# Softmax factors applied after the AV product, and the samples' key and output loads in another order

**Profiler page.** One profiled execution on the slowest core, in us unless ns is written; L12 is line 12 of the kernel. 1 busy time (PEld: TensorE's weight loads), 2 busy tenths in 40 slices (PEclk: granted clock), 3 DMA queues, 4 the chain that ended last, 5 costly groups with the idle time before them and its releaser, 6 DMA issues.

```text
span 2902.4 us, 42303 instructions
## 1 busy us (share of the span) xinstructions
PE 2530.6 (87%) x15731; PEld 2228.7 (77%) x15731; DVE 1358.6 (47%) x2746; ACT 687.7 (24%) x1187; POOL 678.2 (23%) x515
## 2 busy tenths in 40 slices
PE   3968999996867788979969895879899999999996
PEld 3968889995756676857756663879898888889894
DVE  5036999995466666123334445321612222222226
ACT  3024221112234444112223333110311110101011
POOL 5211222221100000100011010221544343434333
PEclk9979999998999999989989996889899999999999
DMA  5142331323211110245644435241111111111101
GB/s 197 54 106 56 95 106 42 120 89 81 87 56 38 36 43 24 70 157 175 181 140 155 139 124 187 80 163 50 44 44 44 43 43 43 40 35 42 43 29 62
DMA packets 174266, 244.03 MB, mean 84 GB/s; under 512 B 44401, under 2 KB 150034, under 8 KB 164754
## 3 DMA queue, kind: packets, MB, share of 16 engines
q1 hardware_dynamic: 140498, 204.03, 21.9%
q10 hardware_dynamic: 33600, 37.80, 3.8%
HBM read 180.00 MB, written 59.08 MB: 82 GB/s over the span
## 4 chain that ended last, share of the span: by engine, by line
PE 53%; DVE 22%; issue 8%; ACT 4%; SPq 4%; DMA 4%; DVEq 3%; POOL 2%; ACTq 0%; POOLq 0%; PEldq 0%
DVE masks L1738 7%; PE ps L1256 4%; PE ps L1255 4%; PE ps L1257 4%; PE ps L1277 4%; PE ps L1276 4%; PE ps L1275 4%; DVE maskS L1738 3%; PE ps L787 2%; PE ps L788 2%; PE ps L789 2%; PE ps L865 2%; PE ps L866 2%; PE ps L867 2%; PE ps L974 2%
## 5 line engine op out<-in xcount | busy, mean ns | idle before, releaser
L417 POOL TENSOR_TENSOR pool_go<-pool_go 128x1 f32<-128x1 f32 x73 | 16.2, 222 | 1985.6 <-PE ps L867 930.1
L2134 DVE TENSOR_TENSOR res<-res,ps 128x512 f32<-128x512 f32 (+1 forms) x270 | 184.6, 686 | 516.7 <-PE ps L1277 516.7
L422 POOL TENSOR_TENSOR w_lo<-raw,w_hi 128x512 fp32r<-128x512 f32 x292 | 378.0, 1326 | 10.5
L865 PE MATMUL ps<-xt_hi,w_hi 128*128 128x368 f32 x768 | 260.6, 339 | 5.6 <-ACT kT L1366 5.3
L1255 PE MATMUL ps<-xt_hi,w_hi 128*128 128x368 f32 x768 | 253.7, 330 | 4.0 <-SPq L374 4.0
L866 PE MATMUL ps<-xt_lo,w_hi 128*128 128x368 f32 x768 | 255.4, 333 | 0.0
L867 PE MATMUL ps<-xt_hi,w_lo 128*128 128x368 f32 x768 | 254.4, 331 | 0.0
L1256 PE MATMUL ps<-xt_lo,w_hi 128*128 128x368 f32 x768 | 254.2, 331 | 0.0
L1257 PE MATMUL ps<-xt_hi,w_lo 128*128 128x368 f32 x768 | 253.7, 330 | 0.0
L1275 PE MATMUL ps<-w_hi,a_hi 128*128 128x512 f32 (+1 forms) x576 | 227.0, 394 | 8.5 <-DVE res L2134 8.5
L1277 PE MATMUL ps<-w_lo,a_hi 128*128 128x512 f32 (+1 forms) x576 | 227.0, 394 | 0.0
(11 more groups left out here) (296 smaller groups left out, 5924.1 us busy)
## 6 DMA issues: line engine op xcount, KB each, us to landing
raw<-w_stream SPq DMA_DIRECT2D x73, 1024.0 KB, 5.0
kpg<-cache_k SPq DMA_DIRECT2D x128, 128.0 KB, 2.2
qT_d<-kT ACTq DMA_DIRECT2D x48, 184.0 KB, 1.9
gate_d<-kT ACTq DMA_DIRECT2D x48, 184.0 KB, 1.9
gst<-gate_d SPq DMA_DIRECT2D x16, 552.0 KB, 5.2
gvog_d<-kT ACTq DMA_DIRECT2D x64, 128.0 KB, 1.9
qraw<-qT_d SPq DMA_DIRECT2D x64, 128.0 KB, 2.9
vpg<-cache_v ACTq DMA_DIRECT2D x64, 128.0 KB, 2.7
```

Of the source, the lines that this page charges most:

```text
L422: last = pool.tensor_tensor(w_lo[:, s, part], raw[:, s, part], w_hi[:, s, part].bitcast(F32), ALU.subtract)
L865: pe.matmul(out, hi, xt_hi[:, k, cols], start=k == 0, stop=False)
```

**Old kernel.**

| what | us |
|---|---|
| median of 3 runs | 2904.61 (2902.66 to 2908.83) |
| the profiled execution's own time | 2904.36 |
| its span in the profile | 2902.4 |
| TensorE busy | 2530.6 (87%) |
| VectorE busy | 1358.6 (47%) |
| ScalarE busy | 687.7 (24%) |

**Task.**

```python
s = jnp.einsum('bqngd,bqknd->bqngk', qg, k_sel).astype(jnp.float32) * hd ** -0.5
s = jnp.where(valid[:, :, None, None, :], s, -jnp.inf)
p = jax.nn.softmax(s, axis=-1).astype(v_sel.dtype)
return jnp.einsum('bqngk,bqknd->bqngd', p, v_sel).reshape(B, Q, H * hd)
```

**Patch.** In the prompt's attention `normalise` goes away. The transposes now take the exponentials as they are, and wait for `exp_ok` instead of `p_ok`. For each pair of heads, `reciprocals` makes two diagonal matrices with one over the row sums; `av` multiplies a matrix of ones by them, which puts the factors of the pair, spread over the rows of the output, into PSUM; and `o_out` copies these to SBUF and multiplies the output by them. VectorE's steps stand in another order (`masked_max` ahead of `o_out` and `reciprocals`, `q_split` last), and ScalarE's `q_split` stands after `exp`.

In the samples' attention, a sample's `load_k(4 * b + 5)` is issued ahead of its two groups of value pages; `load_att(1)` to `load_att(3)` are issued ahead of the load of a weight unit; and VectorE evacuates the first two groups of keys before it has built `qblk` and `esel`.

```diff
--- before.py
+++ after.py
@@ -270,12 +270,15 @@
                     ("low_m", [P, 8], I32), ("take", [P, 8], I32), ("cnt", [P, 8]), ("need", [P, 8]))
                 qraw2, qh2, ql2, ptx = region(
                     ("qraw2", [P, 2, G, P]), ("qh2", [P, 2, G, P], F32R), ("ql2", [P, 2, G, P], F32R), ("ptx", [P, P]))
-            kS, pP, ptb, oT = region(
-                ("kS", [P, NKV, 1056], F32R), ("pP", [P, 2, 1056]), ("ptb", [P, 2, 9 * P]), ("oT", [P, 2, P]))
+            kS, pP, ptb, oT, diag0 = region(
+                ("kS", [P, NKV, 1056], F32R), ("pP", [P, 2, 1044]), ("ptb", [P, 2, 9 * P]), ("oT", [P, 2, P]),
+                ("diag0", [P, P]))
             kt, kpg2, vpg, vnew, ptS = region(
                 ("kt", [P, 2, 2, 512]), ("kpg2", [P, 4, 256]), ("vpg", [P, 4, 4, 256]), ("vnew", [DS, 2, 256]),
                 ("ptS", [P, 2, 512]))
             kpg = [kpg01[:, 0, :, :], kpg01[:, 1, :, :], kpg2[:, :, :]]
+            diag = [diag0[:, :], tri[:, :]]
+            ones = winat[:, 0:8, :].rearrange("p t h -> p (t h)")
             qs = ptb[:, 1, 2 * P:6 * P].rearrange("p (j g t) -> p j g t", j=2, g=G)
             ax = [kT3[:, 3, 0:TP], axk[:, 0:TP], axq[:, 0, 0:TP], axq[:, 1, 0:TP]]
         gq, gk, kd, zz, bb, a1T, reset, gv, gvs, s0, sx, kem, qdm, at, ken, wa2, ba, dec, bd64, ostg, gst = region(
@@ -634,7 +637,7 @@
                         u += 1
 
 
-            sp.wait_ge(pv_ok, NH * 8)
+            sp.wait_ge(pv_ok, NH * 16)
             sp.wait_ge(mx_ok, NH * 8)
             for j in range(2):
                 for n2 in range(2):
@@ -670,16 +673,19 @@
                 if b >= 2:
                     sp.wait_ge(d_o, b - 1)
                 sp.dma_start(vnew[:, b % 2, :], vs_d[DS * b:DS * b + DS, :]).then_inc(vn_in[b % 2], 16)
+                if b + 1 < DB:
+                    load_k(4 * b + 5)
                 for grp in range(2, 4):
                     if b >= 1:
                         sp.wait_ge(s_done, 4 * (b - 1) + grp + 1)
                     load_pages(sp, vpg[:, grp, :, :], cache_v, b, grp, vg_in[grp])
                 if b + 1 < DB:
-                    load_k(4 * b + 5)
                     load_k(4 * b + 6)
+            sp.wait_ge(d_qk, DB)
+            for c in range(1, 4):
+                load_att(c)
             load_units(U_PA + 3, U_PA + 4)
-            sp.wait_ge(d_qk, DB)
-            for c in range(1, KC):
+            for c in range(4, KC):
                 load_att(c)
             barrier(sp, 4)
 
@@ -965,7 +971,7 @@
                 i = hh // NH
                 r = rows_of(i)
                 if j == 0:
-                    pe.wait_ge(p_ok, hh + 1)
+                    pe.wait_ge(exp_ok, hh + 1)
                 before = batches_before(hh, j % 2) + j // 2
                 if before:
                     pe.wait_ge(pt_a if j == 1 else pt_v, before)
@@ -994,6 +1000,10 @@
                                         probs_t(hh + half, m)[:, 0:r], start=m == 0, stop=final)
                         if final:
                             ins.then_inc(pv_ok, 1)
+                pe.wait_ge(p_ok, p + 1)
+                for half in range(2):
+                    pe.matmul(ps[HD * half:HD * half + HD, 6, 2 * P:2 * P + r], ones[:r, :], diag[half][:r, 0:r],
+                              start=True, stop=True).then_inc(pv_ok, 1)
 
             for f in range(F_EARLY, F_START):
                 fill(f)
@@ -1455,8 +1465,6 @@
             f = F_START
             for hh in range(NH * NT):
                 i = hh // NH
-                if hh % G == G - 2 and (hh + 2) // G + 1 < NKV * NT:
-                    q_split((hh + 2) // G + 1)
                 if batches_of(i) > 1:
                     size = min(4, i + 2 - 4)
                     act.wait_ge(pt_tr, tr_before(hh) + 2)
@@ -1466,6 +1474,8 @@
                 if f < fills_by(hh):
                     fill_out(f)
                     f += 1
+                if hh % G == G - 2 and (hh + 2) // G + 1 < NKV * NT:
+                    q_split((hh + 2) // G + 1)
             barrier(act, 3)
 
 
@@ -1805,6 +1815,7 @@
                                   ALU.subtract).then_inc(c_ks_ok, 1)
 
             dve.memset(ps[:, 4, 0:P], 0.0)
+            dve.memset(ones, 1.0)
             dve.wait_ge(misc_out, 16 * 6)
             dve.memset(vnat[HD:P, 8, :], 0.0)
             dve.drain()
@@ -1841,44 +1852,69 @@
                 else:
                     dve.tensor_copy(probs_t(hh, 0)[:, 0:META], ps[:, 4, 0:META]).then_inc(pt_v, 1)
 
-            def normalise(hh):
-                i, m = hh // NH, hh % NH
+            def reciprocals(p):
+
+                i, m = p // 8, 2 * p % NH
                 r = rows_of(i)
-                inv = small[:r, 12 + m % 2:13 + m % 2]
-                part = pP[:r, hh % 2, 0:keys_of(i)[0]]
-                dve.wait_ge(exp_ok, hh + 1)
-                dve.reciprocal(inv, rsum[:r, m:m + 1])
+                dve.wait_ge(exp_ok, 2 * p + 2)
+                dve.reciprocal(small[:r, 12:14], rsum[:r, m:m + 2])
                 dve.drain()
-                dve.tensor_scalar(part, part, inv, None, ALU.mult).then_inc(p_ok, 1)
+                for half in range(2):
+                    last = dve.tensor_scalar(diag[half][:r, 0:r], ident[:r, 0:r], small[:r, 12 + half:13 + half],
+                                             None, ALU.mult)
+                last.then_inc(p_ok, 1)
 
             def o_out(p):
                 r = rows_of(p // 8)
                 if p >= 2:
                     dve.wait_ge(att_out[p % 2], 16 * (p // 2))
-                dve.wait_ge(pv_ok, 2 * p + 2)
-                dve.tensor_copy(oT[:, p % 2, 0:r], ps[:, 6, P * (p % 2):P * (p % 2) + r]).then_inc(o_ev, 1)
+                dve.wait_ge(pv_ok, 4 * p + 4)
+                dve.tensor_copy(oT[:, p % 2, 0:r], ps[:, 6, 2 * P:2 * P + r])
+                dve.drain()
+                dve.tensor_tensor(oT[:, p % 2, 0:r], ps[:, 6, P * (p % 2):P * (p % 2) + r], oT[:, p % 2, 0:r],
+                                  ALU.mult).then_inc(o_ev, 1)
 
             q_split(0)
             q_split(1)
             masked_max(0)
             masked_max(1)
-            normalise(0)
             for hh in range(NH * NT):
-                if hh % G == G - 2 and (hh + 2) // G + 1 < NKV * NT:
-                    q_split((hh + 2) // G + 1)
                 evac_p(hh, 0)
-                if hh >= 3 and hh % 2:
-                    o_out((hh - 3) // 2)
-                if hh + 1 < NH * NT:
-                    normalise(hh + 1)
                 if batches_of(hh // NH) == 3:
                     evac_p(hh, 2)
                 if hh + 2 < NH * NT:
                     masked_max(hh + 2)
+                if hh % 2:
+                    if hh >= 3:
+                        o_out((hh - 3) // 2)
+                    reciprocals(hh // 2)
+                if hh % G == G - 1 and (hh + 1) // G + 1 < NKV * NT:
+                    q_split((hh + 1) // G + 1)
             o_out(NH * NT // 2 - 1)
             barrier(dve, 3)
 
 
...
+            kt_lower(0)
             dve.memset(qblk[:, :, :, :], 0.0)
             dve.drain()
             dve.wait_ge(d_cst, 16 * 4)
...
+            kt_lower(1)
             for b in range(DB):
                 dve.tensor_scalar(esel[:, b, :, :], delta[:, None, :].broadcast_to((TS, NH, DS)), bsel[:, b:b + 1],
                                   None, ALU.mult)
             dve.drain().then_inc(d_set, 1)
...
-            kt_lower(0)
-            kt_lower(1)
```

More of the change, by code:

```diff
@@ L1914, in _ @@
             kt_lower(0)
+            dve.memset(qblk[:, :, :, :], 0.0)
+            dve.drain()
+            dve.wait_ge(d_cst, 16 * 4)
+            for j in range(2):
+                for n2 in range(2):
+                    rows, col = slice(HD * n2, HD * n2 + HD), 32 * (2 * j + n2)
+                    dve.tensor_copy(qblk[rows, j, :, col:col + 32].rearrange("p b (g t) -> p b g t", t=DS),
+                                    qs[rows, j, :, :].rearrange("p g (b t) -> p b g t", t=DS))
             kt_lower(1)
+            for b in range(DB):
+                dve.tensor_scalar(esel[:, b, :, :], delta[:, None, :].broadcast_to((TS, NH, DS)), bsel[:, b:b + 1],
+                                  None, ALU.mult)
+            dve.drain().then_inc(d_set, 1)
             for b in range(DB):
```

**Estimate beforehand.** The prediction took a VectorE-ScalarE ring through `normalise` to bound the prompt's attention. It counted 35 to 40 us there and 12 us in the samples' attention, together about 49 us, giving 2856 us, between 2824 and 2884.

**After the run.** The edit saved 2.4% of the run time.

The kernel after took 2839.41 us (median of 4 runs, 2835.35 to 2839.98) against 2906.72 us for the kernel before beside it. The ratio is 0.9763, 95% interval 0.9748 to 0.9777: 67 us less. A ratio is formed from the fast runs of both kernels, so it can differ a little from the quotient of the two medians.

A forecast was written before the change was run, and what follows sets the result against it.

The forecast's parts named there:

- a ring bounds the stage: Prompt's attention: VectorE masks, awaits that head's exponential to normalise, then masks the next; maskings start 3.71 us apart.
- taking `normalise` out of the ring is worth 35 to 40 us: Prompt's attention: VectorE masks while ScalarE works, transposes wait for the exponential alone; 35 to 40 us gained.
- Half of the idle time stays: Prompt tiles 0 to 7: of about 87 us TensorE idle time, the remaining ring and in-order queues keep about half.
- New work for TensorE, 14 us: Prompt's attention: two small products per pair, estimated at 0.2 us for each of 72 pairs, add 14 us.
- VectorE's side: Prompt's attention: VectorE's new diagonals and second multiplication about replace what `normalise` cost.
- The samples' part, 12 us: Samples' attention: earlier output loads remove nearly all of the 12.0 and 8.9 us waits; with earlier keys, 12 us.
- The way to the other side: Prompt's attention: TensorE stalls at the diagonals' product for VectorE's reciprocals, 1 us per 72 pairs; ends near 2928 us.

**Why the prediction was right in its time and wrong in its cause.**

**The main cause.** In the prompt's attention the new place of the query split on VectorE is enough for the whole gain. The split is a step that comes once in four heads: ScalarE makes the high part of the queries, VectorE then the low part. Before, VectorE stood 83.0 us in 35 waits at the head of its queue for ScalarE's half, which was queued behind an exponential; the evacuation and the normalisation of the step stood behind it, and TensorE waited for the rows. Moving VectorE's half from the head of that step to the end of the next one, where ScalarE's half has long been done, and nothing else, cut the wait to 0.8 us and took the kernel from 2909.43 to 2851.09 us (ratio 0.9808, 0.9790 to 0.9826). The rest of the gain is the samples' part, measured alone at a ratio of 0.9949 (0.9933 to 0.9966), about 15 us. All of the change without the factors took 2838.23 us, ratio 0.9759; the whole change 2839.41 us, ratio 0.9763. They can't be told apart.

Where the time went, in us. The 143 intervals from one masking to the next are added up from VectorE's timeline in each trace. In the kernels that have the split in its old place it stands in the 35 intervals of the third column. Tile 7 goes from its first masking to the first of tile 8.

| kernel | prompt stage, first to last AV product | 35 intervals with the old place of the split | the other 108 | tile 7 |
|---|---|---|---|---|
| before | 528.6 | 176.2 | 352.5 | 70.3 |
| VectorE's half of the split moved, nothing else | 475.3 | 113.6 | 361.8 | 63.7 |
| whole change, split left in its old place | 487.4 | 162.2 | 324.4 | 70.4 |
| whole change without the factors | 475.4 | 113.7 | 361.7 | 63.7 |
| whole change | 474.8 | 116.0 | 357.9 | 69.3 |

**That a ring bounds the stage, in which VectorE must wait for an exponential in order to normalise it: this step failed.** The prediction read the ring from two maskings 3.71 us apart in tile 7. VectorE did wait for the exponential there, but for 0.75 us, and did other work most of the time; its timeline before shows the wait in brackets:

```profile
1111.91 0.17 DVE L1850 RECIPROCAL small<-rsum 128x1 f32<-128x1 f32 x1 [0.75 <-ACTq L1449]
```

In the whole stage such waits came to 13.8 us, against 83.0 at the split, which the prediction did not price. And taking `normalise` out of the ring won nothing in tile 7: with the factors and the split in its old place the tile took 70.4 us, against 70.3 before; with the split moved and `normalise` kept, 63.7. The gain of the split's move lies in the steps with a split alone: their 35 intervals went from 176.2 to 113.6 us, the other 108 from 352.5 to 361.8.

**That taking `normalise` out of the ring is worth 35 to 40 us: right as a thing that helps, wrong as what made the gain.** With the split left in its old place, the rest of the change took 2851.86 us, and the prompt stage was 41.2 us shorter than before. So the factors, with the rest of VectorE's new order, would have brought about what was forecast had the split stayed where it was, though nothing in the tile from which the forecast was read; why they help in the others is not settled. That the forecast came near is in this part luck: a second step, which it did not price, was moved along. On top of the split's move they add nothing: the stage is 474.8 us long with them and 475.4 without. The split's move (53 us) and the factors (41) are not to be added; together they are worth 54.

**Half of the idle time stays: nearly right; but a term is missing.** The prediction put 87 us of TensorE's idle time into tiles 0 to 7, let about half stay, and counted 35 to 40 us after 14 us of new work. (Half of 87 less 14 is 29.5; 35 to 40 come out only if the 14 are taken off before halving.) Over the whole stage the idle time was 95.5 us before and 39.6 after, so 55.9 us went. TensorE's busy time hardly rose, from 432.48 to 433.93 us, though the new products are in it: at a granted clock of 1.00 instead of 0.96 the old work took some 14 us less. The forecast had no term for the clock, and this about covers the 17 us by which 2839.41 lies under it.

**New work for TensorE, 14 us: right.** Compared with the kernel that has all but the factors, TensorE in the prompt stage is idle for 18.4 us less and busy for 15.9 us more. What the factors freed, their products filled, and not evenly: tiles 2 to 6 took 8.4 us less than without the factors (233.1 against 241.5), tile 7 took 5.6 us more. VectorE's side was a little better than forecast: its diagonals and second multiplication did not just replace `normalise`, since its busy time is 278.16 us against 301.17 with `normalise`; that did not make the stage shorter.

**The samples' part, 12 us: right.** The stretch from the prompt's last AV product to the next stage shrank by 11.6 us in the whole change, and by 15.5 us with this part alone. The wait of 12.0 us for the outputs became 0.2 us, and TensorE's 8.9 us behind it went; the earlier keys brought 3.1 us in the whole change and 7.6 alone.

**The way to the other side did not come.** TensorE was to stand 1 us per pair at the product with the diagonals; those products waited 1.8 us in all.

**Masking ahead of normalising is no gain in itself.** With rows still normalised ahead of the transposes, that order made the kernel slower (2920.93 us against 2910.57, ratio 1.0043, 1.0026 to 1.0060), though it had the split moved too. VectorE's waits for exponentials were then 0.6 us, so the wait of the forecast ring was gone and nothing was won. TensorE's wait for normalised rows rose from 78.5 to 105.7 us; that this is because the masking of another head came in between is read from the order of the steps.

**What to carry to other kernels.**

Before pricing an arithmetic change, list every wait of the in-order engine in that stage, the rare ones too: here a step that comes once in four turns, with a wait of about 2.4 us (83.0 us over 35), was worth more than taking the multiplication out of each turn (53 us against 41). When an engine waits for another at the head of a step, see how much later its part can stand: here it went behind two more maskings and normalisations, by when the other engine's part was done, and TensorE's wait for it did not grow (2.4 us in all, before and with the split moved). This cost nothing that the runs show, while arithmetic that frees the same idle time can fill it with new work. A change of several parts needs each part alone and the whole without each: here two parts were worth 53 and 41 us alone, and 54 together.

**What was not expected of the hardware.**

The granted clock of TensorE over the prompt's attention was 0.96 before and 1.00 with the split moved. Of the two levels, 1.2 and 2.4 GHz, TensorE was thus at the lower one for part of the stage before, a stage in which it stood idle in many short waits. With the same work it was busy for 432.48 us before and for 418.07 us in the kernel with all but the factors, 14.4 us less, beside 37.6 us less idle time; these two make up the 52 us between the two stretches. That the fewer waits raised the clock is argued from these rows; no run set the clock by itself. Idle time alone does not settle it: the kernel with the masking ahead of `normalise` had a clock of 0.97 over its prompt stage, with TensorE idle for more of it (109.0 of 539.8 us) than before (95.5 of 528.0).
